# A two-layer hybrid trunk: next layer's loads held back, dummy products before TensorE's jump, and the last output half on ScalarE and GpSimd

### Which function is being tuned?

```python
for l in range(DEPTH):                                  # 2
    proj = x @ w_in[l]
    ...                                                 # three mixers on disjoint columns of proj
    x = layer_norm(DEEPNORM_ALPHA * x + heads_out @ w_out[l], ln1_g[l], ln1_b[l])
    ffn = grouped_moe(x, router_w, router_b, exp_w_gate[l], exp_w_up[l], exp_w_down[l])
    x = layer_norm(DEEPNORM_ALPHA * x + ffn, ln2_g[l], ln2_b[l])

def grouped_moe(x, router_w, router_b, w_gate, w_up, w_down):
    scores = jax.nn.sigmoid(h @ router_w)
    ...                                                 # best of 4 groups, top 2 experts inside it, gate weights
    for e in range(N_EXPERTS):                          # 16
        he = jax.nn.silu(h @ w_gate[e]) * (h @ w_up[e])
        out = out + gate[:, e:e + 1] * (he @ w_down[e])
```

### What was edited?

Five edits. From the third load of layer 1 on, SyncE waits until TensorE has turned the first block of that layer's input. Eight dummy products stand at the end of the experts' branch of layer 0, in front of TensorE's jump; `keep_busy` moves to where the branch can call it. The dummies in each layer's routing grow from 4 to 6 in front of the slot count and from 2 to 3 in front of the first gather. At the end VectorE finishes three output halves; for the fourth it only gives the negated mean, ScalarE normalizes it from PSUM, GpSimd multiplies by the gain and adds the bias, and the store waits for GpSimd. GpSimd's two operations come behind its last loads.

```diff
--- before.py
+++ after.py
@@ -546,6 +546,11 @@
                     for later in range(4, KD):
                         pe.wait_ge(*done("s_first", l, later - 3))
                         inc(gather(0, later, side_cols(bank[later % 4], 0)), "t_first")
+
+        def keep_busy(b, n):
+
+            for i in range(n):
+                T.matmul(bank[b][:, 0:S], ident[:], level_mask[:, 0:4], start=True, stop=True)
 
         def experts_t(pe, l, rounds):
             N, st = NE * rounds, Steps(l, rounds)
@@ -734,6 +739,8 @@
                 st.have(pe, "t_gather", KD)
             st.skip(pe, "t_hid_more")
             st.skip(pe, "t_y_more")
+            if rounds == 1 and l < L - 1:
+                keep_busy(7, 8)
 
         def affine_x1(out_, in_, l, k):
 
@@ -946,6 +953,7 @@
                 for i, name in enumerate(("ln2_g", "ln2_b")):
                     sp.dma_start(ln_rows[1][i], t[name][l].partition_broadcast(P)).then_inc(ln_loaded.sem, 16)
 
+            first_of = [min(n for n, q in enumerate(loads) if q[0] == l) for l in range(L)]
             for n, (l, name, h, parts) in enumerate(loads):
                 if n and loads[n - 1][0] < l:
                     norm2_rows(l - 1)
@@ -954,6 +962,8 @@
                 if n == 4:
                     load_small()
                 slot = slot_of[n]
+                if l and n == first_of[l] + 2:
+                    sp.wait_ge(*done("t_x", l, 1))
                 if before[n] is not None:
                     sp.wait_ge(*done(*last_use(*loads[before[n]][:3])))
                 if slot >= NSLOT and (before[n] is None or loads[before[n]][0] < l):
@@ -973,7 +983,10 @@
             norm2_rows(L - 1)
             for n in range(2 * TT):
                 j, cs = n // 2, slice(BCOL * (n % 2), BCOL * (n % 2) + BCOL)
-                sp.wait_ge(out_ready, n + 1)
+                if n < 2 * TT - 1:
+                    sp.wait_ge(out_ready, n + 1)
+                else:
+                    sp.wait_ge(masks_done, 2)
                 sp.dma_start(out[0, tile_(j), cs], x_tm[:, j, cs]).then_inc(x_moved, 16)
             sp.wait_ge(x_moved, 16 * 3 * TT)
 
@@ -1063,6 +1076,10 @@
                                 pool.dma_start(dst, src).then_inc(gn_loaded.sem, 16)
                         for i, name in enumerate(("ln1_g", "ln1_b")):
                             pool.dma_start(ln_rows[0][i], t[name][l].partition_broadcast(P)).then_inc(gn_loaded.sem, 16)
+            pool.wait_ge(*ln_loaded(L - 1))
+            pool.wait_ge(*done("s_rstd", L - 1))
+            step(G.tensor_tensor(x_tm[:, 1, BCOL:], x_tm[:, 1, BCOL:], ln_rows[1][0][:, BCOL:], ALU.mult))
+            G.tensor_tensor(x_tm[:, 1, BCOL:], x_tm[:, 1, BCOL:], ln_rows[1][1][:, BCOL:], ALU.add).then_inc(masks_done, 1)
 
 
         @block.tensor
@@ -1072,11 +1089,6 @@
                 for q in (a,) if first_columns else (a, a + 1):
                     pe.wait_ge(slot_full[slot_of[q]], landed[q])
                 return ring[:, slot_of[a]:slot_of[a] + 2].rearrange("p h k n -> p (h k) n")
-
-            def keep_busy(b, n):
-
-                for i in range(n):
-                    T.matmul(bank[b][:, 0:S], ident[:], level_mask[:, 0:4], start=True, stop=True)
 
             rows_chain = Chain("t_rows")
 
@@ -1510,7 +1522,7 @@
                     m = T.matmul(bank[0][:, j * 2 * NE:j * 2 * NE + 2 * NE], logit_q[:, j, :], quarters[:], start=True, stop=True)
                 inc(m, "t_route")
 
-                keep_busy(1, 4)
+                keep_busy(1, 6)
                 pe.wait_ge(*done("v_sel", l))
                 chosen = sel_b[:].rearrange("p j e -> p (j e)")
                 T.matmul(bank[5][:, 0:TT * NE], tri_b[:], chosen, start=True, stop=True)
@@ -1518,7 +1530,7 @@
 
                 pe.wait_ge(*done("s_xhi", l))
                 pe.wait_ge(*done("v_xlo", l, 2))
-                keep_busy(1, 2)
+                keep_busy(1, 3)
                 pe.wait_ge(*done("v_first", l, 1))
                 for k in range(4):
                     inc(gather(0, k, side_cols(bank[k], 0), next_tile=None if k else lambda: pe.wait_ge(*done("v_first", l, 2))), "t_first")
@@ -1630,7 +1642,7 @@
                     if hf:
                         c.join(dve)
                         inc(V.bn_aggr(bn2[:, j, :], bn6[:, j].rearrange("p a b -> p (a b)")), "v_var")
-                        if which and j == 0 and l < L - 1:
+                        if which and j == (0 if l < L - 1 else 1):
                             dve.wait_ge(*done("v_var", l, 2 * which + j + 1))
                             inc(V.tensor_scalar(neg_mean[:, 0:1], bn2[:, j, 0:1], -1.0, None, ALU.mult), "v_nmean")
 
@@ -1708,9 +1720,8 @@
                 else:
                     sums(1, 1)
                     dve.wait_ge(*ln_loaded(l))
-                    for j in range(TT):
-                        for hf in range(2):
-                            out_half(j, hf)
+                    for n in range(2 * TT - 1):
+                        out_half(n // 2, n % 2)
 
             for l in range(L):
 
@@ -2324,11 +2335,16 @@
                     else:
                         for j in range(TT):
                             ln_rstd(1, j)
+                        act.wait_ge(*done("v_nmean", l))
+                        act.wait_ge(*done("s_rstd", l, 4))
+                        do(A.activation(neg_mean[:, 1:2], neg_mean[:, 0:1], ACT.Copy, scale=bn2[:, 1, 1:2]))
+                        inc(A.activation(x_tm[:, 1, BCOL:], bank[3][:], ACT.Identity, scale=bn2[:, 1, 1:2],
+                                         bias=neg_mean[:, 1:2]), "s_rstd")
 
                 two_ways(act, l, experts_and_norm)
 
         for name, signal in SIG.items():
-            last = {"v_z": 1, "v_nmean": 1, "s_rstd": 1, "v_x2": TT}.get(name, 0)
+            last = {"v_z": 1, "v_x2": TT}.get(name, 0)
             assert signal.given == L * signal.per - last, name
 
 
```

### Where does the old version spend its time?

How to read it: one execution, slowest core, us unless ns; L and a number is a source line. 1 busy time by engine, 2 the same in 40 slices (tenths; PEclk the granted TensorE clock), 3 DMA queues, 4 the chain that set the end, 5 groups by cost and what they waited for, 6 DMA issues and landing times. The chain is left out here.

```text
span 852.0 us, 13222 instructions
## 1 busy us (share of the span) xinstructions
PE 804.8 (94%) x5553; PEld 438.1 (51%) x5553; DVE 312.8 (37%) x638; ACT 188.7 (22%) x395; POOL 27.5 (3%) x106
## 2 busy tenths in 40 slices
PE   8999999988999999999699999999899999999994
PEld 8888566545433333333278886665453433333331
DVE  1296446553311212112343964464533211111214
ACT  1142323333111211000211423233421111100001
POOL 7200000000000000000020000000000000000000
PEclk9999999997999999999979999999899999999997
DMA  8955200396999999999965342003989999999992
GB/s 270 326 188 193 105 2 2 120 425 260 339 418 421 421 420 422 421 421 422 399 210 197 134 165 100 2 6 144 423 340 347 423 420 420 422 421 422 420 422 112
DMA packets 55172, 245.87 MB, mean 289 GB/s; under 512 B 8468, under 2 KB 13184, under 8 KB 30528
## 3 DMA queue, kind: packets, MB, share of 16 engines
q1 hardware_dynamic: 54096, 241.97, 71.4%
q0 software_dynamic: 1008, 2.95, 1.1%
HBM read 243.85 MB, written 1.05 MB: 287 GB/s over the span
## 5 line engine op out<-in xcount | busy, mean ns | idle before, releaser
L591 PE MATMUL bank<-ring,xg 128*64 128x512 f32 x528 | 130.5, 596 | 1.9 <-ACT xg L740 1.9
L1118 PE MATMUL bank<-x_cm,ring 128*128 128x256 f32 x576 | 128.2, 384 | 1.1 <-ACT x_cm L2096 0.9
L1118 PEld LDWEIGHTS bank<-x_cm,ring 128*128 128x128 f32 x576 | 110.5, 193 | 17.9 <-issue 1.6
L591 PE MATMUL bank<-ring_more,xg 128*64 128x512 f32 x432 | 109.1, 596 | 0.0
L834 DVE TENSOR_TENSOR y_lo<-bank,y_hi 128x512 fp32r<-128x512 f32 x32 | 22.1, 691 | 196.5 <-ACT y_hi L764 180.0
L591 PEld LDWEIGHTS bank<-ring,xg 128*64 128x64 f32 x528 | 38.9, 137 | 64.0 <-issue 60.2
L591 PEld LDWEIGHTS bank<-ring_more,xg 128*64 128x64 f32 x432 | 32.9, 137 | 60.3 <-issue 58.1
L623 PE MATMUL bank<-ring,x_cm 128*64 128x512 f32 x256 | 58.6, 597 | 1.1 <-DVE g_col L810 1.1
L1125 PE MATMUL bank<-ring,x_cm 128*128 128x512 f32 x128 | 57.7, 599 | 0.0
L1462 PE MATMUL bank<-ring,x_cm 128*128 128x512 f32 x128 | 55.6, 592 | 0.0
L623 PE MATMUL bank<-ring_more,x_cm 128*64 128x512 f32 x240 | 54.9, 595 | 0.0
(11 more groups left out here) (386 smaller groups left out, 888.0 us busy)
## 6 DMA issues: line engine op xcount, KB each, us to landing
ring<-in_exp_w_up SPq DMA_DIRECT2D x38, 1024.0 KB, 14.0
ring<-in_exp_w_gate SPq DMA_DIRECT2D x32, 1024.0 KB, 14.7
ring<-in_exp_w_down SPq DMA_DIRECT2D x32, 1024.0 KB, 15.0
ring_more<-in_exp_w_down SPq DMA_DIRECT2D x30, 1024.0 KB, 13.9
ring_more<-in_exp_w_gate SPq DMA_DIRECT2D x30, 1024.0 KB, 14.7
ring<-in_w_in SPq DMA_DIRECT2D x24, 1024.0 KB, 8.2
ring_more<-in_exp_w_up SPq DMA_DIRECT2D x24, 1024.0 KB, 15.0
ring<-in_w_out SPq DMA_DIRECT2D x8, 1024.0 KB, 6.3
```

The source lines that it names most:

```text
L591: m = T.matmul(b[half_of(n, i), :], x[:, 4 * h + k, :], w[:, k, :], start=(h == 0 and k == 0), stop=(h == 1 and k == 3))
L1118: m = T.matmul(out_, w[:, k, c:c + n], x_cm[:, k, :], start=(k == 0), stop=(k == KD - 1))
```

### What were the times without the change?

| | |
|---|---|
| Median of 3 runs | 856.96 us (856.76 to 857.52) |
| Profiled execution, its own time | 853.69 us |
| Span of the profiled execution | 852.0 us |
| TensorE products, busy | 804.8 us (94%) |
| VectorE, ScalarE, GpSimd busy | 312.8, 188.7, 27.5 us |
| Mean granted clock of TensorE | 0.976 of full speed |
| Data moved | 245.87 MB, mean 289 GB/s |

### What was expected?

TensorE, busy for 94% of the span, was taken to count through its gaps, granted clock and the tail behind its last product. Terms 2.0 + 2.1 - 1.0 + 1.0 = 4.1 us gave 852.9 us, between 849.6 and 856.4.

### Faster or slower?

The edit saved 1.0% of the run time.

The changed kernel took 847.49 us, median of four runs (846.27 to 848.68), beside 856.86 us for the kernel before in the same comparison: a ratio of 0.9896, 95% interval 0.9868 to 0.9925. The forecast was 852.9 us, 849.6 to 856.4. Run again on another chip it took 847.71 us beside 856.06 (11 runs of the kernel before, 850.61 to 858.27), ratio 0.9913, interval 0.9886 to 0.9940. Executions of one kernel differ by some microseconds, and TensorE's clock falls at other places in each: those of the kernel before ran from 850.2 us (mean granted clock 0.980) to 858.3 us (0.974).

What follows compares the result with a forecast made beforehand.

Steps and rivals of the forecast that it cites:

- The jump: At the change of layers, TensorE's 2.2 us late start was read as fetching the next layer's code; 2.0 us credited.
- The routing: In layer 0's routing, two more dummies might keep the clock up: 4.3 us at a half chance, 2.1 us credited.
- the third dummy: In front of the first gather in both layers, with six dummies in layer 1: 1.0 us lost.
- The price of the fall: Layer 0's routing stretch of 9.1 us would take about 4.8 at full clock: 4.3 us to be had.
- The tail: At the end, the last output half leaves VectorE, which spends 1.5 us on it: 1.0 us credited.
- The rival: Bunched loads stretch VectorE's jump from 1.74 to 6.27 us, delaying the third projection: 4.5 us lost, 859.5 us; slower 0.08.

### Why was the prediction wrong: the direction held, the size did not?

The main cause of the gain is the change of layers: with the held loads and the eight dummies before TensorE's jump alone, the kernel took 846.92 us (ratio to the kernel before 0.9903, 0.9872 to 0.9934), as fast as with the whole change on the same chip (847.71 us, 0.9913).

**The jump: right, 2.2 us.** The prediction read the 2.2 us between ScalarE's rows and TensorE's first turned block, an idle time without a releaser, as the fetch of the jump's code behind the weights, and credited 2.0. With the held loads alone the block started 0.05 us behind the rows; with the dummies alone it was 2.2 us late as before. The instruction packet that is read as the jump's code moved 4.2 us after the last scatter began while the weight queue was full, and 1.5 us after it once that was idle. From the last scatter to the first product of the next projection it took 11.0 to 11.3 us in the three traces with neither of the two edits, and 9.2 us in all four with held loads.

**The step that failed: the change of layers was priced as the jump alone.** The sum credited 2.0 us for the two edits there; alone they measured 9.1 us (5.7 to 11.0 by the interval). The prediction counted the clock in the routing and not here, though the table by stretch of the kernel before had it at 0.50 to 0.53 from 422 to 436 us, across the turned blocks and the start of the next projection. In the first two profiled executions the stretch from the last scatter to the next output projection fell from 160.8 to 155.9 us: 2.1 us of the 4.9 up to the projection, which is the jump, and 2.3 us in the projection's first 160 products, before and after:

```profile
431.32 37.03 PE L1118 MATMUL bank<-x_cm,ring 128*128 128x256 f32 x160 [0.87 <-ACT x_cm L2096]
```

```profile
429.08 34.77 PE L1130 MATMUL bank<-x_cm,ring 128*128 128x256 f32 x160 [1.44 <-ACT x_cm L2107]
```

How the two edits share this is not shown. With the eight dummies the clock stayed at 1.00 through the wait for the norm in all four traces; without them it fell there in all four. But the 160 products took 34.77 us with the held loads alone as well, and even in the one execution with the edits of the tail alone, where the clock was back in time without either edit. They took 37.05 us with the dummies alone, and 36.32 in the second execution of the changed kernel, where the clock fell as they began. By the times, held loads alone gained 1.5 us and dummies alone 1.9, far less than the 9.1 of both, measured on another chip; by the traced stretch the parts nearly add up (3.8 and 1.5 us against 4.9). Of the 4.8 us between the traced executions of held loads alone and of both edits, 3.6 stand in layer 1's routing, where neither acts (53.7 against 50.1 us).

**The routing: credited 2.1 less 1.0, not seen.** Two more dummies cut the gap in front of layer 0's slot count from 2.92 to 1.93 us, but the clock fell again and the first expert began at 210.91 us against 211.00. The 1.0 us that the third dummy was to lose did not show either: from the slot count to the first expert of layer 1 it took 9.61 us before and after. Alone, the routing dummies measured a ratio of 0.9956 (0.9918 to 0.9995); on top of the two edits at the change of layers, they and the tail together brought nothing (847.71 against 846.92 us, six runs each, which settle this to about 2 us). The price of the fall was near (4.3 us), its odds are open: from a layer's first output projection to its first expert the traces show 50.1 to 50.4 us or 51.8 to 54.6, the short time in four of ten such stretches with the old dummies and in four of six with the new.

**The tail: credited 1.0, measured none.** From TensorE's last product to the end it took 11.5 us before and after, and the tail alone gave a ratio of 1.0008 (0.9975 to 1.0041). VectorE was to be freed of 1.5 us; GpSimd's two passes of 1.26 and 1.59 us ran beside VectorE and stretched two of its passes from 0.75 to 1.36 and 0.97 us. The two had begun with 0.81 and 0.43 us of GpSimd's pass still to run, and were stretched by 0.61 and 0.22. VectorE still finished 0.4 us sooner after the last product (8.4 against 8.8 us), and the last two stores, now ready together, ended 3.1 us behind it in place of 2.7.
The Trainium skill, "SBUF — State Buffer", section "Who interferes with whom", says that a VectorE instruction with two SBUF inputs contends with a GpSimd instruction that reads SBUF, and that one with at most one SBUF input, outside the modes that use both ports, does not. The trace agrees: the passes that read rows and bias from SBUF grew to 1.36 and 0.97 us, those that read PSUM and one SBUF operand stayed at 0.74.

**The rival: half came true, and cost nothing.** The prediction feared that the bunched loads would stretch VectorE's own jump and delay the third projection. That jump did grow, from 1.74 to 4.51 us, but TensorE's projections ran on without a gap: the 160 products above took 34.77 us, as long as with the tail alone, where VectorE's jump took 1.97 us and the clock was full too.

**The base, and what stays open.** The prediction subtracted from 856.96 us. Over all comparisons the kernel before ran from 850.2 to 858.3 us (26 runs, mean 854.8), the changed one from 846.3 to 849.7 (10 runs, mean 847.8): about 7 us between the means, so the first 9.4 us was on the large side. The three traced executions with both edits at the change of layers are 5.5 us shorter in the mean than the three with neither. 4.5 us of it stand at the change of layers: 2.0 up to the projection, 1.0 in its first 160 products, 1.4 behind them. Another 1.7 us stand between layer 1's first output projection and its first expert, where neither edit acts (50.2 against 51.9 us), and 0.6 us go the other way before layer 0's first expert. By mechanism only the jump's 2.0 us are shown. The rest is placed but not explained: whether the edits move the later falls of the clock or chance does, no run shows.

### What carries over to other kernels?

Where an engine starts late after a branch and its row names no releaser, look at which DMA queue is full: here, holding a few loads until the jump was over cost nothing, since the projection behind it ran without a gap. Price a TensorE gap with the granted clock of the stretch behind it too. Dummies in front of a late jump only moved the fall, in the one trace of them alone, so look first for what ends the gap. Work moved off VectorE to GpSimd gains only what VectorE does not lose by sharing.

### What did the hardware show beside?

The same kernel's mean granted clock ranged from 0.974 to 0.982 over the runs of the kernel before, and its time from 850.2 to 858.3 us, on one core alone. The falls stood elsewhere in each trace: the stretch from layer 1's first output projection to its first expert took 50.2 us in the kernel before and 53.7 us with the tail alone, which touches nothing there. In two executions of the changed kernel the same stretch of layer 0 took 54.1 and 50.2 us. The Trainium skill, "TensorE: Matmul & The Clock Gate", Part 1, says that the window which the gate watches "doesn't reset when your kernel starts", and that the count of slow products at the start of one kernel varies from run to run. These traces agree in that the falls move from run to run; that the window does not reset, no run here shows by itself. So a change of under 1% is to be measured with many runs of both kernels, and a single pair of traces may hide or enlarge a gain by the clock.
